# A third up tile without the root, sample states behind the output projection, and two shift reads around a diagonal product

**Profiler page.** How to read it: one execution, slowest core, us unless ns; L and a number is a source line. 1 busy time by engine, 2 the same in 40 slices (tenths; PEclk the granted TensorE clock), 3 DMA queues, 4 the chain that set the end, 5 groups by cost and what they waited for, 6 DMA issues and landing times.

```text
span 558.1 us, 10290 instructions; the slowest of 8 cores (550.0 to 558.1 us)
## 1 busy us (share of the span) xinstructions
PE 524.1 (94%) x3744; PEld 452.7 (81%) x3744; DVE 270.2 (48%) x648; ACT 146.5 (26%) x341; POOL 28.4 (5%) x23
## 2 busy tenths in 40 slices
PE   5699989999999999999999999999897899999995
PEld 4467656777788678889988878889897899999995
DVE  1445466959765145562375766744203743343004
ACT  1436601432400030001633323346032511112001
POOL 0100335000000000003200000000000000000000
PEclk7799989999999999999999999999898899999998
DMA  7899174360310205225964546445862588787871
GB/s 164 210 245 252 79 212 149 105 225 1 151 70 8 76 1 195 105 78 184 329 244 160 200 171 225 151 155 192 296 200 109 219 305 294 275 288 285 297 270 39
DMA packets 17872, 100.62 MB, mean 180 GB/s; under 512 B 2824, under 2 KB 3228, under 8 KB 7840
## 3 DMA queue, kind: packets, MB, share of 16 engines
q1 hardware_dynamic: 17088, 97.84, 51.7%
q0 software_dynamic: 720, 2.12, 1.2%
q10 hardware_dynamic: 16, 0.02, 0.0%
HBM read 98.30 MB, written 1.67 MB: 179 GB/s over the span
## 4 chain that ended last, share of the span: by engine, by line
PE 84%; DMA 8%; DVE 3%; issue 2%; ACT 2%; DVEq 0%; SPq 0%; ACTq 0%
PE ps L586 24%; PE ps L701 14%; PE ps L1285 7%; DMA w_raw<-weights 6%; PE ps L739 5%; PE ps L740 5%; PE ps L741 5%; PE ps L613 4%; PE ps L1045 3%; DMA x<-x_prefix 2%; PE ps L1257 2%; PE ps L1201 2%; PE ps L1239 2%; PE ps L1005 1%; PE ps L644 1%
## 5 line engine op out<-in xcount | busy, mean ns | idle before, releaser
L586 PE MATMUL ps<-h,w_raw 128*128 128x134 f32 x576 | 66.2, 277 | 0.0
L586 PEld LDWEIGHTS ps<-h,w_raw 128*128 128x128 f32 x576 | 66.1, 189 | 0.0
L586 PE MATMUL ps<-ho,w_raw 128*128 128x134 f32 x448 | 54.4, 279 | 0.0
L586 PEld LDWEIGHTS ps<-ho,w_raw 128*128 128x128 f32 x448 | 52.4, 189 | 0.9 <-issue 0.6
L740 PE MATMUL ps<-w_raw_lo,x_hi 128*128 128x512 f32 x128 | 50.4, 393 | 0.0
L1677 DVE SCALAR_TENSOR_TENSOR ada_part<-w_raw,vec,ada_part 128x256 f32<-128x256 f32 x112 | 48.6, 507 | 0.0
L701 PE MATMUL ps<-x_hi,w_hi 128*128 128x512 f32 x128 | 44.0, 425 | 1.9 <-ACT x_hi L1336 1.8
L701 PE MATMUL ps<-x_lo,w_hi 128*128 128x512 f32 x128 | 40.2, 403 | 1.6 <-DVE x_lo L1697 1.6
L701 PE MATMUL ps<-x_hi,w_lo 128*128 128x512 f32 x128 | 40.5, 398 | 0.0
L1285 PE MATMUL ps<-g_ff,w_raw 128*128 128x134 f32 x352 | 40.4, 277 | 0.0
L1285 PEld LDWEIGHTS ps<-g_ff,w_raw 128*128 128x128 f32 x352 | 40.3, 190 | 0.0
(11 more groups left out here) (364 smaller groups left out, 797.9 us busy)
## 6 DMA issues: line engine op xcount, KB each, us to landing
w_raw<-weights SPq DMA_DIRECT2D x85, 1024.0 KB, 6.2
x<-x_prefix SPq DMA_DIRECT2D x8, 514.0 KB, 9.5
w_raw<-weights SPq DMA_DIRECT2D x4, 512.0 KB, 8.5
xo<-x_own SPq DMA_DIRECT2D x1, 536.0 KB, 7.8
y<-y SPq DMA_DIRECT2D x2, 268.0 KB, 2.1
state<-state_C POOLq DMA_DIRECT2D x1, 512.0 KB, 11.6
C_prompt<-C_out SPq DMA_DIRECT2D x1, 258.0 KB, 7.5
C_sample<-C_outs SPq DMA_DIRECT2D x1, 258.0 KB, 7.3
```

Of the source, the lines that this page charges most:

```text
L586: mm = pe.matmul(out, w[:, k, :], rhs[:, k, :], start=(k == 0), stop=(k == kt - 1), skip_group_check=True)
```

**Starting point.**

| | before |
|---|---|
| median of 3 runs (lowest to highest) | 561.53 us (560.67 to 561.67) |
| profiled execution, its own time | 559.61 us |
| its span, slowest core (all cores) | 558.1 us (550.0 to 558.1) |
| busy: TensorE matmul, weight load, VectorE, ScalarE | 94%, 81%, 48%, 26% |
| chain that ended last: TensorE, DMA, VectorE, ScalarE | 84%, 8%, 3%, 2% |
| mean granted TensorE clock, core 2 (all cores) | 0.972 (0.972 to 0.991) |

**Task.**

```python
h = rms_norm(x, g_pre_mix) * (1 + scale1) + shift1
z = h @ w_in                                   # mLSTM and differential-attention inputs, gates
# mLSTM end state of one sample sequence, the part that the change moves
C_new = decay[..., None, None] * C + jnp.einsum('bsh,bshv,bshd->bhvd', w_end, vb, kb)
n_new = decay[..., None] * n + jnp.einsum('bsh,bshd->bhd', w_end, kb)
...
merged = sigmoid(gm) * (hm @ w_proj_m) + sigmoid(gd) * (hd @ w_proj_d)
y = merged @ w_out
x = x + gate1 * rms_norm(y, g_post_mix)
h2 = rms_norm(x, g_pre_ffn) * (1 + scale2) + shift2
u = h2 @ w_up                                  # 2 x 2816 columns
a, b = u[..., :D_FF], u[..., D_FF:]
conv = conv_b + sum(conv_w[j] * a_ext[:, j:j + T] for j in range(3))
x = x + gate2 * rms_norm((gelu(conv) * b) @ w_down, g_post_ffn)
```

**Patch.** Three things change.

1. `RAW_UP` goes from 2 to 3. The third tile without the root does not run in step with the first two: its 16 products of float32 come after the last product of the x1 norm and ahead of h2. Of the tiles with h2, only one now waits for h2 piece by piece. ScalarE adds the shift to all three raw tiles before its loop over the tiles.
2. The four sample states go from between the two head norms to behind the norm of y, after the last wo tile. They share two banks (6 and 7), two heads in each, and VectorE reads them after the last xs instead of before the norm of hd.
3. VectorE reads the first shift pair ahead of the diagonal product `rs_diag` and the second behind it, and only the third stays where all three were.

```diff
-RAW_UP = 2
+RAW_UP = 3
...
             def sample_state(h):
-                product("Cs", h)
-                pe.wait_ge(*V.after("wk_s"))
-                if reused("Cs", h):
-                    pe.wait_ge(*freed("Cs", h))
-                out = bank("Cs", h)
+                if h % 2 == 0:
+                    product("Cs", h // 2, banks=(6 + h // 2,))
+                    pe.wait_ge(*V.after("wk_s"))
+                    if reused("Cs", h // 2):
+                        pe.wait_ge(*freed("Cs", h // 2))
+                out = bank("Cs", h // 2)[:, h % 2 * 2 * DH:h % 2 * 2 * DH + DH + 1]
                 pe.matmul(out[:, 0:DH], mv_tok[:, h, 0:DH], mk_tok[:, h, :], start=True, stop=True)
...
             turn_rows("gate2", H - 1)
-            for h in range(H):
-                sample_state(h)
             fill(1)
...
             y1_norm(KT // 2 - 1).then_inc(*T.step("y1_norm"))
+            for h in range(H):
+                sample_state(h)
             product("x1_norm", banks=(1,))
...
+            def raw_up(f, k):
+                w = tiles2(slot_of("up", f))
+                for t in range(2):
+                    mm = pe.matmul(bank("up", f)[:, t * (OWN + 2):(t + 1) * (OWN + 2)], w[:, t, k, :], xs[:, k, :],
+                                   start=(k == 0 and t == 0), stop=(k == KT - 1), skip_group_check=True)
...
             for k in range(KT):
                 pe.wait_ge(*V.after("xs", k))
                 pe.wait_ge(*A.after("xs_s", k))
-                for f in range(RAW_UP):
-                    w = tiles2(slot_of("up", f))
...
+                for f in range(RAW_UP - 1):
+                    raw_up(f, k)
                 pe.wait_ge(*A.after("sq_x1", k // 2))
                 mm = pe.matmul(bank("x1_norm")[:, 0:OWN], ones_d[:], sq_y[:, k, :], start=(k == 0), stop=(k == KT - 1))
             mm.then_inc(*T.step("x1_norm"))
-            for ks in (range(0, KT // 2), range(KT // 2, KT)):
-                for f in range(RAW_UP, RAW_UP + 2):
...
+            for k in range(KT):
+                raw_up(RAW_UP - 1, k)
+
+            f = RAW_UP
+            up_bank(f)
+            w = tiles2(slot_of("up", f))
+            for k in range(KT):
+                pe.wait_ge(*A.after("h2", k))
+                pe.wait_ge(*V.after("h2_s", k))
...
-            for f in range(RAW_UP + 2, FT):
+            for f in range(RAW_UP + 1, FT):
...
             key_norm(0)
             key_norm(1)
+            ada_cols("shift", 0)
             dve.tensor_tensor(rs_own[:], rstd[:].rearrange("p (t n) -> p t n", t=NKT), ident.unsqueeze(1).broadcast_to((P, NKT, P)), ALU.mult).then_inc(*V.step("rs_diag"))
+            ada_cols("shift", 1)
             key_lo(3)
...
-            for i in range(3):
-                ada_cols("shift", i)
+            ada_cols("shift", 2)
             key_norm(2)
...
-            for h in range(H):
-                sample_state(h)
             branch("dnorm", hd, rstd_d)
...
                     dve.tensor_scalar(xs[:, k, own], x1[:, k, own], col(SCALE2, k, 0), None, ALU.mult).then_inc(*V.step("xs", k))
+            for h in range(H):
+                sample_state(h)
             dve.wait_ge(*A.after("rstd", "x1_norm"))
```

More of the change, by code:

```diff
@@ L532, in _ @@
             store(o_C, C_out[:])
-            sp.wait_ge(*V.after("Cs", H - 1))
+            sp.wait_ge(*V.after("Cs", 1))
             store(o_Cs, C_outs[:])
@@ L985, in sample_state @@
             def sample_state(h):
-                product("Cs", h)
-                pe.wait_ge(*V.after("wk_s"))
-                if reused("Cs", h):
-                    pe.wait_ge(*freed("Cs", h))
-                out = bank("Cs", h)
+                if h % 2 == 0:
[4 more added lines that the diff above has]
+                out = bank("Cs", h // 2)[:, h % 2 * 2 * DH:h % 2 * 2 * DH + DH + 1]
                 pe.matmul(out[:, 0:DH], mv_tok[:, h, 0:DH], mk_tok[:, h, :], start=True, stop=True)
-                pe.matmul(out[:, DH:DH + 1], mk_tok[:, h, :], ones[0:DEC_T, 0:1], start=True, stop=True).then_inc(*T.step("Cs", h))
+                pe.matmul(out[:, DH:DH + 1], mk_tok[:, h, :], ones[0:DEC_T, 0:1], start=True, stop=True).then_inc(*T.step("Cs_h", h))
             def diff_scores(h):
@@ L1228, in up_bank @@
                 pe.wait_ge(*loaded("up", f))
+            def raw_up(f, k):
[3 more added lines that the diff above has]
+                                   start=(k == 0 and t == 0), stop=(k == KT - 1), skip_group_check=True)
+                if k == KT - 1:
+                    mm.then_inc(*T.step("up", f))
+                    T.also("used", "up", f)
             for f in range(RAW_UP):
@@ L1246, in _ @@
             mm.then_inc(*T.step("x1_norm"))
-            for ks in (range(0, KT // 2), range(KT // 2, KT)):
-                for f in range(RAW_UP, RAW_UP + 2):
[L1250 to L1261, removed]
-            for f in range(RAW_UP + 2, FT):
+            for k in range(KT):
[6 more added lines that the diff above has]
+                pe.wait_ge(*V.after("h2_s", k))
+                for t in range(2):
+                    mm = pe.matmul(bank("up", f)[:, t * OWN:(t + 1) * OWN], w[:, t, k, :], h2[:, k, :],
+                                   start=(k == 0 and t == 0), stop=(k == KT - 1), skip_group_check=True)
+            mm.then_inc(*T.step("up", f))
+            T.also("used", "up", f)
+            for f in range(RAW_UP + 1, FT):
                 up_bank(f)
@@ L1596, in gelu @@
                 act.activation(conv[:, f % 2, :], conv[:, f % 2, :], ACT.Gelu_apprx_tanh).then_inc(*A.step("gelu", f))
-            for f in range(FT):
[L1599 to L1608, removed]
+            for f in range(RAW_UP):
+                act.wait_ge(*T.after("up", f))
+                out = bank("up", f)[:, 0:2 * (OWN + 2)].rearrange("p (t n) -> p t n", t=2)
+                act.activation(up_shift[:, f], out[:, :, OWN:OWN + 2], ACT.Copy).then_inc(*A.step("up_shift", f))
+                act.wait_ge(*A.after("up_shift", f))
+                act.wait_ge(*V.after("a_n", f))
+                for cond, cols in OWN_CUTS:
+                    a = a_ext[:, f, HALO + cols.start:HALO + cols.stop]
+                    act.activation(a, a, ACT.Identity, bias=up_shift[:, f, 0, cond:cond + 1]).then_inc(*A.step("a", f))
+            for f in range(FT):
+                if f >= RAW_UP:
+                    act.wait_ge(*T.after("up", f))
                     act.activation(a_ext[:, f, HALO:EXT], bank("up", f)[:, 0:OWN], ACT.Copy).then_inc(*A.step("a", f))
@@ L1995, in sample_state @@
             def sample_state(h):
-                dve.wait_ge(*T.after("Cs", h))
-                out = bank("Cs", h)
+                dve.wait_ge(*T.after("Cs_h", H - 1))
+                out = bank("Cs", h // 2)[:, h % 2 * 2 * DH:h % 2 * 2 * DH + DH + 1]
                 f = inter[:, h, DEC_T - 1:DEC_T]
                 dve.scalar_tensor_tensor(out=C_outs[:, h, 0:DH], in0=state[:, 0, h, 0:DH], scalar=f, in1=out[:, 0:DH], op0=ALU.mult, op1=ALU.add).then_inc(*V.step("Cs0", h))
-                dve.scalar_tensor_tensor(out=C_outs[:, h, DH:DH + 1], in0=vec[:, V_N0 + h:V_N0 + h + 1], scalar=f, in1=out[:, DH:DH + 1], op0=ALU.mult, op1=ALU.add).then_inc(*V.step("Cs", h))
+                dve.scalar_tensor_tensor(out=C_outs[:, h, DH:DH + 1], in0=vec[:, V_N0 + h:V_N0 + h + 1], scalar=f, in1=out[:, DH:DH + 1], op0=ALU.mult, op1=ALU.add).then_inc(*V.step("Cs", h // 2))
             for h in range(H):
```

**After the run.** Faster: a run takes 1.4% less time than it did.

The changed kernel took 553.79 us (median of 4 runs) against 561.10 us of the kernel before, measured beside it. The ratio is 0.9862, with a 95% interval of 0.9841 to 0.9883: 1.4% faster. One of the four, at 571.63 us, fell into a slower state of the chip, as a run of any kernel now and then does; the ratios leave such runs out. The profiled execution took 552.49 us against 559.61; the spans of its cores are 544.3 to 550.9 us, against 550.0 to 558.1, and their mean fell from 554.76 to 547.71 us, by 7.05 us.

The account below looks back on a forecast made before the run. TensorE, busy for 94% of the span, was taken to bound the kernel. Gains of 3 (shift reads), 2.4 (samples with clock) and 3.2 us (third raw tile) summed to 8.6 us, giving 553.0 us, between 549.8 and 557.0.

Parts of the forecast that it names:

- The shift pairs: VectorE's diagonal product: earlier reads end TensorE's 2.47 us idle; 2.5 us plus up to 1.7 us of clock, 3 us expected.
- The samples: Behind the last wo tile, the sample products fall into the 2.83 us wait for the first xs, saving 1.9 us.
- The clock at the first xs: First eight xs matmuls: perhaps half of the 1.1 us they lose at half clock comes back.
- The third raw tile: Up tiles: fills the 2.30 us wait for h2, recovers most of 1.6 us of slow clock; net 3.2 us.
- The new wait for the first gate: Up tiles: VectorE's third product pair before the first gate and earlier reuse of the first bank; 0.4 us taken off.

**Why the prediction was right, and where one step missed.**

The prediction was 553.0 us, 8.6 us faster; measured were 553.79 us and 7.3 us. The main cause is as predicted: TensorE sets the end of this kernel, and three blocks of time went from its path. The mean over the cores is 2.8 us less around the shift pairs, 2.2 us less between the head norms and the output projection, and 2.9 us less in the up tiles, and each part of the change, made alone, brought its own block: 2.8, 2.0 and 2.9 us, at times of 0.9944, 0.9955 and 0.9952 of the kernel before.

- **The shift pairs** (predicted 3 us). TensorE had waited 2.47 us until VectorE had read the first pair. That wait is gone on all cores, and with it the half clock that four of the eight showed behind it: the stretch took 83.3 us on the cores that had kept their clock and 84.8 on those that had not, and takes 80.9 to 81.9 us now. VectorE's subtraction, pushed behind a second read, did not end later: it took 1.21 us instead of 3.40. Before, it had run for 2.3 us beside a GpSimd instruction and ended 1.08 us behind it; now it starts as that instruction ends. The stretch behind kept its length, so the gain carried.
- **The samples** (predicted 1.9 us for the products). They left the path for 2.2 us in this run and 2.0 us when moved alone. The fill, TensorE's next products, starts 1.9 us earlier after the head norm. Of this some 0.4 us is lost again at the first product of the output projection (wo): it came 0.67 us or more behind VectorE's last read of a projection bank on all 24 cores of the three executions with the samples moved, against 0.35 us on the quickest cores of every kernel that had them in the old place. The four products less in the turn of the banks give the norm of y the last projection's bank, so this wait now comes ahead of those for wo instead of last among them. That is read from the order in the program; it was not tested. What made up for it was the load of wo's weights: before, core 2 waited 2.4 us for it and two others up to 1.6, and in the first execution after none did. Whether the change brought that is open: in the second execution of the changed kernel the load came last on four cores, at 1.7 to 1.9 us where the others waited 1.7, and with the samples moved alone one core waited 3.0 us for it.
- **The clock at the first xs** (predicted: half of the 1.1 us at the first eight products comes back). This is the step that failed. Nothing came back, and it got worse, by 0.7 us in the mean of the two profiled executions: before, the clock had fallen there on four of eight cores, after the change on all eight, and the stretch went from 10.2 to 10.9 us. Part of the 0.7 is luck: over the four profiled kernels with this wait empty the stretch took 10.5 us in the mean, with 22 of 32 cores fallen, and over the three with samples in it 10.9 us, with 23 of 24. That is 0.4 us. A fall also costs more than the 1.1 us that the prediction saw in the first eight products: 1.7 us over the whole stretch (10.9 us against 9.2). The prediction had counted on the 1.9 us of TensorE work that now stands in the wait. It depends on which work, as far as these runs show. With the sample products (4 rows, 128 columns or one) in the wait and 1.0 to 1.1 us of it left, the clock fell on 16 of 17 cores over three profiled executions. With full products (128 rows, 134 columns) as long and the same 1.0 to 1.1 us left it fell on none of six, all in one execution. With the wait empty, 2.8 us, it fell on 17 of 27. The Trainium skill, "TensorE: Matmul & The Clock Gate", section "What's actually happening", says that a monitor sets the clock by how busy the array has been recently, and these traces agree in so far as with full products ahead it stayed at 2.4 GHz on those six cores. The busy time of the profile, 1.95 us with samples and 1.86 us with full products, does not tell the two apart.
- **The third raw tile** (predicted 3.2 us: 2.3 for the wait, most of 1.6 for the clock, less 0.4 for a new wait). Measured 2.9 us. The wait of 2.30 us for h2 closed, and the half clock behind it, on seven of eight cores before, is gone on all eight: the stretch fell by 3.1 us on those seven and by 1.5 us on the eighth, to 74.5 us on every core. The new wait for the first gate was seen ahead but mis-sized: 0.8 us instead of 0.4. VectorE has three pairs of products to read before it starts the first convolution, and ScalarE loads a table (1.28 us) ahead of the first gelu: on core 2 the first gate runs from 437.5 to 438.0 us, while TensorE is ready for its bank at 437.4. What each of the two adds was not taken apart.
- **The sum.** The mean span fell by 7.05 us where the terms had 8.6. The clock at the first xs was 1.2 us off (0.5 forecast as gain, 0.7 lost), the third tile 0.3 and the shift pairs 0.2 too high, the samples 0.3 too low. Two stretches that the change does not touch moved as well, as they do from one execution to the next: the middle of the kernel was 0.5 us shorter and the first root product 0.7 us later. So it is partly luck that the total came so near. 8.6 - 1.2 - 0.3 - 0.2 + 0.3 + 0.5 - 0.7 is 7.0.

Still open: whether full products hold the clock in every execution, of which one was profiled; whether it is the four rows or the single-column products that let it fall; and the 0.4 us at the first wo product.

**What to carry to other kernels.**

When TensorE sets the end, look for its waits and close them with work that is due anyway, or have the other engine serve it first; two waits of 2.5 and 2.3 us closed, and 1.9 us of products moved into a third, gave 1.4% here. Add the clock behind a wait to its price, and read it on all cores, since one core's trace shows it fallen where the next one's does not. Small products (4 rows) fill a wait but did not keep the clock through it; full ones did on six cores of six that had 1.0 to 1.1 us of the wait left, at no gain in the kernel's time here, as they were extra work. If there is a choice of what to move into a wait, full products are the better bet. And where products are pulled ahead, ask when their banks come free: the reader's queue (three raw tiles, a table load) became the next wait.

**What the runs showed of the hardware.**

- Matmuls of 4 rows that kept TensorE busy for 1.9 us ahead of a wait of 1.0 to 1.1 us were followed by half clock (1.2 GHz; a mean of 0.84 over the 10.9 us stretch) on 16 of 17 cores; matmuls of 128 rows for the same time on none of six, and both of the cores that fell with those had 2.5 and 3.0 us of wait left.
- The same wait of 2.8 us, empty, was followed by a fallen clock on one of five cores in one profiled execution and on seven of eight in another. One execution is a poor witness of what a wait costs.
- The same VectorE subtraction of 128 by 1024 took 3.40 us where a GpSimd instruction on four partitions ran over its first 2.3 us, and 1.21 us where it started 0.1 us before that one ended (GpSimd's ended at 76.78 us, the subtraction started at 76.69). Three VectorE instructions of this size started while one of GpSimd ran (the subtraction before, and the diagonal product before and after). Each ended 1.07 to 1.08 us behind the end of that one, whether it had been under way beside it for 1.2, 1.9 or 2.3 us, as if it had hardly come forward meanwhile. And GpSimd's second of two like multiplications (L558), started 1.1 us before a VectorE instruction ended, took 3.36 us, against 2.38 us for the first (L556).
